# Retention's plain products and the merge's product as seven products of quarter blocks, with block sums on VectorE and GpSimd

**Trace summary.** One profiled execution on the slowest core, in us unless ns is written; L12 is line 12 of the kernel. 1 busy time (PEld: TensorE's weight loads), 2 busy tenths in 40 slices (PEclk: granted clock), 3 DMA queues, 4 the chain that ended last, 5 costly groups with the idle time before them and its releaser, 6 DMA issues.

```text
span 1913.7 us, 22236 instructions
## 1 busy us (share of the span) xinstructions
PE 1777.1 (93%) x7308; PEld 931.3 (49%) x7309; DVE 532.6 (28%) x1226; ACT 376.2 (20%) x690; POOL 171.3 (9%) x376
## 2 busy tenths in 40 slices
PE   7998998999989989999999999999999988898886
PEld 6644333867533348657765484444443323233232
DVE  7834202787430032421573130010140000000002
ACT  3343211223231120141321000111041110110101
POOL 0210221000012200000000000000001110110110
PEclk9899999999989989999999999999999999999998
DMA  9006599474439964324313434331458999999995
GB/s 378 26 1 265 236 420 418 172 292 188 166 114 414 422 268 165 135 99 153 122 54 144 159 149 153 155 132 55 176 199 357 422 422 422 422 422 422 422 422 236
DMA packets 70731, 468.88 MB, mean 245 GB/s; under 512 B 7880, under 2 KB 12656, under 8 KB 15360
## 3 DMA queue, kind: packets, MB, share of 16 engines
q1 hardware_dynamic: 66304, 457.56, 58.9%
q10 hardware_dynamic: 4352, 10.35, 1.5%
HBM read 466.82 MB, written 1.06 MB: 244 GB/s over the span
## 4 chain that ended last, share of the span: by engine, by line
PE 72%; DMA 17%; DVE 6%; ACT 2%; issue 2%; SPq 0%; POOL 0%; ACTq 0%; DVEq 0%; POOLq 0%
PE bank L255 18%; DMA ring_sb<-stream 17%; PE bank L268 14%; PE bank L2866 11%; PE bank L1828 4%; PE bank L2909 4%; PE bank L2876 4%; PE bank L2803 2%; PE bank L301 2%; PE bank L1027 1%; PE bank L2106 1%; PE bank L589 1%; PE bank L1017 1%; PE bank L1463 1%; PE bank L607 0%
## 5 line engine op out<-in xcount | busy, mean ns | idle before, releaser
L2866 PE MATMUL bank<-ring_sb,scratch_sb 128*64 128x512 f32 x1536 | 345.8, 597 | 56.0 <-DMA ring_sb<-stream 49.8
L268 PE MATMUL bank<-xT_sb,ring_sb 128*128 128x256 f32 x1216 | 264.5, 379 | 0.0
L2866 PEld LDWEIGHTS bank<-ring_sb,scratch_sb 128*64 128x64 f32 x1536 | 115.1, 137 | 282.0 <-issue 273.2
L268 PEld LDWEIGHTS bank<-xT_sb,ring_sb 128*128 128x128 f32 x1216 | 230.6, 190 | 33.6 <-issue 2.5
L255 PE MATMUL bank<-ring_sb,xT_sb 128*128 128x512 f32 x416 | 179.4, 592 | 0.0
L255 PE MATMUL bank<-ring_sb,scratch_sb 128*128 128x512 f32 x384 | 170.5, 606 | 7.3 <-ACTq L2470 3.9
L2909 PE MATMUL bank<-ring_sb,scratch_sb 128*64 128x512 f32 x768 | 171.9, 596 | 0.0
L3027 DVE TENSOR_TENSOR scratch_sb<-scratch_sb,bank 128x256 f32<-128x256 f32 (+1 forms) x32 | 17.7, 554 | 407.6 <-PE bank L2866 280.9
L255 PEld LDWEIGHTS bank<-ring_sb,xT_sb 128*128 128x128 f32 x416 | 78.9, 190 | 97.7 <-issue 97.3
L2876 PE MATMUL bank<-scratch_sb 128*128 128x512 f32 x256 | 123.7, 606 | 0.0
L255 PEld LDWEIGHTS bank<-ring_sb,scratch_sb 128*128 128x128 f32 x384 | 74.2, 194 | 100.2 <-issue 92.3
(11 more groups left out here) (412 smaller groups left out, 1588.4 us busy)
## 6 DMA issues: line engine op xcount, KB each, us to landing
ring_sb<-stream SPq DMA_DIRECT2D x432, 1024.0 KB, 11.3
rows_sb<-rows ACTq DMA_DIRECT2D x12, 512.0 KB, 4.7
xT_sb<-xT SPq DMA_DIRECT2D x2, 512.0 KB, 7.4
x_sb<-x SPq DMA_DIRECT2D x1, 1024.0 KB, 19.7
scratch_sb<-bias_by_distance ACTq DMA_DIRECT2D x1, 1024.0 KB, 5.2
out<-x_sb ACTq DMA_DIRECT2D x2, 512.0 KB, 2.6
scratch_sb<-decay ACTq DMA_DIRECT2D x1, 768.0 KB, 5.2
small_sb<-small SPq DMA_DIRECT2D x1, 640.0 KB, 10.8
```

What stands on the lines that cost most here:

```text
L268: mm = pe.matmul(t[:, m * SEQ:(m + 1) * SEQ], w[:, k % 4, n0:n0 + P], actT[:, k, :], start=k == 0, stop=k == kt - 1)
L2866: mm = pe.matmul(t[e * TILE:(e + 1) * TILE, :], self.xs[e][:, kk, :], ws[e][:, k, :], start=kk == 0, stop=kk == KT - 1, skip_group_check=True)
```

**Starting point.**

| what | value |
|---|---|
| three executions | 1907.45, 1908.48, 1912.69 us, median 1908.48 us |
| profiled execution | span 1913.7 us |
| TensorE busy | 1777.1 us (93%) |
| VectorE busy | 532.6 us (28%) |
| ScalarE busy | 376.2 us (20%) |
| GpSimd busy | 171.3 us (9%) |
| HBM | 245 GB/s over the span; slices 31 to 39 of 40 at 422 GB/s |
| share of the chain that ended last | TensorE 72%, DMA 17%, VectorE 6% |

**Reference program.**

```python
# h: (256, 1024); cv, cg: (256, 2048); gc: (256, 1024)
cv, cg, gc = h @ w_v, h @ w_g, h @ w_gc
o_c = silu(cg) * rmsnorm(retention(rot(cq), rot(ck), cv))     # 4 heads of 512 values
merged = sigmoid(ga)*(o_a @ w_branch_a) + sigmoid(gb)*(o_b @ w_branch_b) \
       + sigmoid(gc)*(o_c @ w_branch_c)                       # w_branch_c: (2048, 1024)
x = x + gt1 * (merged @ w_out)                                # w_out: (1024, 1024)
h2 = rmsnorm(x, norm2_g) * (1 + sc2) + sh2                    # then the experts: hier_moe_2(h2)
```

**Modification.** A product of 256 tokens by 1024 columns is split into two blocks of tokens, two of rows of the weights and two of columns. It was eight products of blocks, and is now seven: sums of the activations' blocks (S1 to S4) are made once for each operand, sums of the weights' blocks in place in the ring's slots (one on GpSimd, then T2, T4 and T1 on VectorE), partial results are kept by ScalarE, and VectorE joins them into three of the four quarters. Two such products replace the four of v, two the four of g, and one each stands for the gate, the branch's output (with twice the rows) and the merge. One slot of the ring is lent to the sums of the activations until the gate is done. The merge's first quarter product stands ahead of its last transposition, and its chunks are finished in another order.

```diff
+    def borrow_slot(self):
+
+        s = self.order.pop(0)
+        return s, self.released[self.last[s]]
+
+    def hand_back(self, s, key):
+
+        b, k = self.T.jobs[key]
+        self.lent[s] = (self.T.ready[b], k + 1)
+        self.order.append(s)
...
+class ActSums:
+
+
...
+    def block(self, i, h):
+        return self.actT[:, h * self.half:(h + 1) * self.half, i * P:(i + 1) * P]
+
+    def add(self, eng, steps, j):
+
+        S, A = self.home, self.block
+        out = S[:, j, :, :]
+        if j == self.S3:
+            steps(eng.tensor_tensor(out, A(0, 0), A(1, 0), ALU.subtract))
+        elif j == self.S1:
+            steps(eng.tensor_tensor(out, A(1, 0), A(1, 1), ALU.add))
+        elif j == self.S2:
+            steps(eng.tensor_tensor(out, S[:, self.S1, :, :], A(0, 0), ALU.subtract))
+        else:
+            steps(eng.tensor_tensor(out, A(0, 1), S[:, self.S2, :, :], ALU.subtract))
+        eng.sem_inc(self.net.sem("acts_summed"), 1)
...
+class Seven:
+
+
+
+
+
+
+
...
+        net.n_sevenths += 1
+        us = [net.next_unit() for _ in range(kt // 2)]
+        q = kt // 8
+        self.B00, self.B10, self.B01, self.B11 = (us[n * q:(n + 1) * q] for n in range(4))
+        net.sevenths[key] = self
...
+    def quarter(self, pe, bank, units, act, first, last):
+
+        half = self.kt // 2
+        for k in range(half):
+            w = self.net.slot(units[k // 4]).rearrange("p (k n) -> p k n", k=4)
+            mm = pe.matmul(bank[:, :], act(k), w[:, k % 4, :], start=first and k == 0, stop=k == half - 1,
+                           skip_group_check=True)
+        return mm
...
+    def run(self, pe, name, banks=range(BANKS)):
+
+        net, T, key = self.net, self.net.T, self.key
+        parts, snaps = net.sem("part_ready"), net.sem("part_kept")
+        wide, down = net.sem("pool_summed"), net.sem("weights_summed")
+        if name == "P1":
+            for u in self.B00:
+                net.await_unit(pe, u)
+            self.Y = T.open(pe, (key, "Y"), banks)
+            self.quarter(pe, self.Y, self.B00, self.block(0, 0), True, False).then_inc(parts, 1)
+        elif name == "P7":
+            pe.wait_ge(wide, self.n + 1)
+            act = self.summed(pe, ActSums.S3)
+            self.W = T.open(pe, (key, "W"), banks)
+            self.quarter(pe, self.W, self.B01, act, True, False).then_inc(parts, 1)
+        elif name == "P2":
+            for u in self.B10:
+                net.await_unit(pe, u)
+            pe.wait_ge(snaps, self.count("P1"))
+            T.close((key, "Y"), self.quarter(pe, self.Y, self.B10, self.block(0, 1), False, True))
+        elif name == "P3":
+            for u in self.B11:
+                net.await_unit(pe, u)
+            act = self.summed(pe, ActSums.S4)
+            self.Z = T.open(pe, (key, "Z"), banks)
+            self.quarter(pe, self.Z, self.B11, act, True, False).then_inc(parts, 1)
+        elif name == "P6":
+            pe.wait_ge(down, 3 * self.n + 1)
+            act = self.summed(pe, ActSums.S2)
+            X = T.open(pe, (key, "X"), banks)
+            T.close((key, "X"), self.quarter(pe, X, self.B00, act, True, True))
+            net.release(self.B01, (key, "X"))
+        elif name == "P5":
+            pe.wait_ge(down, 3 * self.n + 3)
+            pe.wait_ge(snaps, self.count("P3"))
+            act = self.summed(pe, ActSums.S1)
+            T.close((key, "Z"), self.quarter(pe, self.Z, self.B11, act, False, True))
+            net.release(self.B11, (key, "Z"))
+        elif name == "P4":
+            pe.wait_ge(down, 3 * self.n + 2)
+            pe.wait_ge(snaps, self.count("P7"))
+            T.close((key, "W"), self.quarter(pe, self.W, self.B10, self.block(1, 1), False, True))
+            net.release(self.B00 + self.B10, (key, "W"))
+
+    def run_all(self, pe, names=("P1", "P7", "P2", "P3", "P6", "P5", "P4")):
+        for name in names:
+            self.run(pe, name)
...
+    def first_sum(self, pool):
+
+        net = self.net
+        for u in self.B01 + self.B11:
+            net.await_unit(pool, u)
+        for a, b in zip(self.B01, self.B11):
+            net.po(pool.tensor_tensor(net.slot(a), net.slot(b), net.slot(a), ALU.subtract))
+        pool.sem_inc(net.sem("pool_summed"), 1)
+
+    def sum(self, dve, name):
+
+        net, T = self.net, self.net.T
+        if name == "T2":
+            dve.wait_ge(net.sem("pool_summed"), self.n + 1)
+            dve.wait_ge(net.sem("part_ready"), self.count("P1"))
+            into, one, two, op = self.B00, self.B00, self.B01, ALU.add
+        elif name == "T4":
+            T.take(dve, (self.key, "Y"))
+            into, one, two, op = self.B10, self.B10, self.B00, ALU.subtract
+        else:
+            dve.wait_ge(net.sem("part_ready"), self.count("P3"))
+            into, one, two, op = self.B11, self.B11, self.B00, ALU.subtract
+        for o, a, b in zip(into, one, two):
+            net.dv(dve.tensor_tensor(net.slot(o), net.slot(a), net.slot(b), op))
+        dve.sem_inc(net.sem("weights_summed"), 1)
...
+    def keep_part(self, act, name):
+
+        net = self.net
+        bank, out = {"P1": (self.Y, self.C[2]), "P7": (self.W, self.C[3]), "P3": (self.Z, self.C[1])}[name]
+        act.wait_ge(net.sem("part_ready"), self.count(name))
+        net.ac(act.activation(out, bank[:, :], ACT.Copy))
+        act.sem_inc(net.sem("part_kept"), 1)
...
+    def join_parts(self, dve):
+
+        net, s, C, key = self.net, self.net.dv, self.C, (self.key, "X")
+        dve.wait_ge(net.sem("part_kept"), self.count("P3"))
+        s(dve.tensor_tensor(C[3], C[3], C[1], ALU.subtract))
+        t = net.T.take(dve, key)
+        s(dve.tensor_tensor(C[2], C[2], t[:, :], ALU.add))
+        net.T.free(dve, key)
+        s(dve.tensor_tensor(C[3], C[3], C[2], ALU.add))
+
+    def finish(self, dve, q):
+
+        net, s, C = self.net, self.net.dv, self.C
+        key = (self.key, "W" if q == 2 else "Z")
+        t = net.T.take(dve, key)
+        s(dve.tensor_tensor(C[q], C[2 if q == 1 else q], t[:, :], ALU.add))
+        if q != 1:
+            net.T.free(dve, key)
+        dve.sem_inc(net.sem("quarter_out"), 1)
...
-            net.product(pe, ("ret_v", b), net.xT)
-        for b in range(4):
-            net.product(pe, ("ret_g", b), net.xT)
+        quarters = lambda dst, b: [dst[:, i, (2 * b + c) * 512:(2 * b + c + 1) * 512] for i in range(NT) for c in range(2)]
+        for b in range(2):
+            Seven(net, ("ret_v", b), sums, quarters(self.vv, b)).run_all(pe)
+        for b in range(2):
+            Seven(net, ("ret_g", b), sums, quarters(self.g, b)).run_all(pe)
+        gate = Seven(net, ("ret_gate", 0), sums, [self.gate[2 * c + i] for i in range(NT) for c in range(2)])
+        low, high = range(4), range(4, 8)
         pe.wait_ge(self.s("rotated"), 8)
...
                 T.close(("ret_S", h), mm)
             if h >= 1:
...
                         mm = pe.matmul(t[:, :], A[:, SEQ:TRI], self.vv[:, 1, vs], start=False, stop=True)
                     T.close(("ret_o", g, i), mm)
-                self.gate_part(pe, g // 2, g % 2)
+                for name in self.BESIDE[g]:
+                    gate.run(pe, name, high)
+        net.hand_back(self.lent, (("ret_gate", 0), "Z"))
         for n in range(4):
             for i in range(NT):
...
-        pe.wait_ge(self.s("oT_kept"), 8)
-        self.tensor_branch(pe, self.catT, kt=16)
+        pe.wait_ge(self.s("oT_kept"), self.base("oT_kept") + 8)
+        temps = [self.g[:, 0, c * 512:(c + 1) * 512] for c in range(3)]
+        self.out_sums = ActSums(net, self.catT, self.vv.rearrange("p i d -> p (i d)"), 16)
+        Seven(net, "ret_out", self.out_sums, [None] + temps, 16).run_all(pe)
...
-                s(act.activation(self.vv[:, i, b * 512:(b + 1) * 512], t[:, :], ACT.Copy))
-                T.free(act, (("ret_v", b), i))
-                act.sem_inc(self.s("v_kept"), 1)
-        for b in range(4):
-            for i in range(NT):
-                t = T.take(act, (("ret_g", b), i))
-                s(act.activation(self.g[:, i, b * 512:(b + 1) * 512], t[:, :], ACT.Silu))
-                T.free(act, (("ret_g", b), i))
+        for b in range(2):
+            v = net.sevenths["ret_v", b]
+            v.keep_part(act, "P1")
+            v.keep_part(act, "P7")
+            v.keep_first(act)
...
                 s(act.activation(self.ta, t[:, :], ACT.Square, accum_out=self.small[:, j:j + 1]))
                 act.sem_inc(self.s("squares"), 1)
-            self.keep_gate(act, h // 2, h % 2)
+            if h == 0:
+                gate.keep_part(act, "P1")
+                gate.keep_part(act, "P7")
+            elif h == 1:
+                gate.keep_first(act, ACT.Sigmoid)
+                gate.keep_part(act, "P3")
         for n in range(4):
             for i in range(NT):
...
                 act.sem_inc(self.s("oT_kept"), 1)
+        for q in (1, 3, 2):
+            gate.out_ready(act, q)
```

(233 more changed lines are left out.)

15 lines of the change are left out of this document (8 added, 7 removed).

**Estimate beforehand.** TensorE was taken to set the time where the change acts, the experts behind being bound by the stream. 28.0 us removed, less 4.2 given back, plus 1.6 filled, saves about 25 us: 1883 us predicted, 1876 to 1894.

**Effect.** Faster: a run takes 1.1% less time than it did.

The changed kernel takes 1889.63 us (median of 4 executions, 1884.26 to 1894.16) against 1910.59 us (median of 4, 1907.45 to 1914.54): a ratio of 0.9885 with a 95% interval of 0.9858 to 0.9913, so about 22 us (1.15% of 1910.59) are saved. The profiled execution took 1894.16 us (span 1892.4 us), the slowest of the four.

The account below looks back on a forecast made before the run.

Parts of the forecast that it names:

- 28.0 us of removed matmuls: One eighth of the matmuls of v and g, gate, output and merge removed from TensorE: together 28.0 us.
- 4.2 us given back at the merge's end: Second norm's matmuls start about 8 us behind the merge's last product, where before 3.8 us: 4.2 us given back.
- 1.6 us of idle time filled: The merge's first quarter product, ahead of the last transposition, fills about 1.6 us of idle TensorE.
- The main cause: TensorE sets the time where the change acts; one eighth of these matmuls is removed, together 28.0 us.
- 13.8 us had been forecast: Products of v and g, 110.0 us before: one eighth of their matmuls removed, 13.8 us.
- the sums do hide: Per seven products, about 11 us of VectorE sums against 24 us of TensorE; TensorE should not wait.
- The strongest way to a slower kernel: GpSimd and VectorE delay each other, sums stretch fourfold, VectorE sets the pace at some 30 us per seven products: about 1922 us.
- 3.5 us for its matmuls: Merge, 27.7 us before: one eighth of its matmuls removed, 3.5 us.
- 8 us had been reckoned: Merge's end: VectorE's 11.4 us after P5 against P4's 3.4 us; second norm's matmuls start about 8 us after the last product.
- 7.2 us had been forecast: Product of the output, 58.0 us before: one eighth of its matmuls removed, 7.2 us.
- the 25 us predicted: Net gain over the whole change: 28.0 - 4.2 + 1.6, about 25 us.
- time saved ahead of the experts moves the end: The experts are bound by the stream, but their phase starts when TensorE reaches it, so time saved earlier moves the end.

**Why the prediction was right, and where its terms were off.**

The prediction was 1883 us (1876 to 1894), from 28.0 us of removed matmuls, less 4.2 us given back at the merge's end, plus 1.6 us of idle time filled. The kernel took 1889.63 us, 22 us less by the ratio of 0.9885 (17 to 27 us by its interval).

**The main cause was right: TensorE paces the changed stretch, and one eighth of its matmuls there is gone.** With the first of the seven quarter products computed twice, so that there are eight again beside all the new sums and joins, the kernel took 1913.89 us, 1.0009 times the time of before (0.9994 to 1.0024). The gain hangs on the number of matmuls. By stages, v with g and the heads with the gate came back to the time of before (109.87 and 43.01 us against 109.87 and 43.00); the output stayed 1.4 us under it and the merge went 3.3 us above it (38.58 against 35.32 us). The products of v and g are the plainest part: 109.87 us became 96.13 us, 13.74 us less, where 13.8 us had been forecast; made plain again they took 109.87 us, and the kernel 1899.24 us.

**Beside v, g and the gate the sums do hide, as forecast.** It was argued that VectorE's third sum of weights, which must lie between the fourth quarter product in order (P3) and the sixth (P5), fits under the fifth (P6): 2.3 against 3.4 us. The group of these sums shows 2292 ns each, and no quarter product of v, g or the gate was preceded by idle time. VectorE was busy for 108.2 us more in all, most of it where it had stood idle. The Trainium skill, "GPSIMD Engine Reference", section "3.1 Elementwise — side-by-side cycle accounting", states 2293 ns for VectorE and 4497 ns for GpSimd for such an addition of 2048 float32 values; the trace agrees, with 2.29 us, and 4.51 and 4.52 us for GpSimd's first two sums, which began while VectorE stood idle.

**The strongest way to a slower kernel did appear, but off the path.** It was feared that GpSimd and VectorE hold each other up fourfold. They do: in the output's product three additions of 1024 values took 3.98, 5.30 and 5.30 us beside GpSimd's sums, and 1.23, 1.23 and 1.22 us when those sums were left out. GpSimd's timeline of the changed kernel:

```profile
1186.05 5.30 POOL L455 TENSOR_TENSOR ring_sb<-ring_sb 128x2048 f32<-128x2048 f32 x1 [33.32 <-DMA ring_sb<-stream]
...
1297.91 9.97 POOL L455 TENSOR_TENSOR ring_sb<-ring_sb 128x2048 f32<-128x2048 f32 x2 [6.46 <-DMA ring_sb<-stream]
1308.12 5.21 POOL L455 TENSOR_TENSOR ring_sb<-ring_sb 128x2048 f32<-128x2048 f32 x1 [0.24 <-POOL ring_sb L455]
```

For v, g and the gate GpSimd adds once in 24 to 38 us, at 1186.05 for instance, 0.9 us before one sum of VectorE ends (1184.69 to 1186.98 us) and done at 1191.35 us, before the next begins (1191.48 us), and no product of TensorE waited for either. Only at the output did it cost something: the second quarter product waited 1.30 us for GpSimd, whose first sum could start only when the last unit had landed, whose load began when the gate's last product ended. Without GpSimd's work the output's stretch was 48.18 us instead of 49.74. The prediction had left this wait out. Even this price was not paid on top of every other delay: with the merge plain the granted clock was 0.66 from 1293 to 1298 us, the first quarter product ran longer, TensorE did not wait for GpSimd, and the stretch was 49.64 us all the same.

**The merge was sized a little too well.** It was given 3.5 us for its matmuls, 1.6 us for the idle time filled, less 4.2 us: 0.9 us. It saved 0.03 us (35.32 to 35.29 us): in the two traces the matmuls gave 3.4 us and the idle time 1.4 us, and the end took 4.7 us. VectorE's timeline behind the sixth of the merge's seven quarter products (P5), which ended at about 1372.6 us:

```profile
1372.74 0.69 DVE L505 TENSOR_TENSOR scratch_sb<-scratch_sb,bank 128x512 f32<-128x512 f32 x1 [1.91 <-PE bank L386]
...
1381.47 0.69 DVE L2900 TENSOR_TENSOR x_sb<-x_sb,scratch_sb 128x512 f32<-128x512 f32 x1
1383.05 0.22 DVE L1907 TENSOR_SCALAR stat_sb<-stat_sb 128x1 f32<-128x1 f32 x1 [0.89 <-ACTq L1945]
1384.05 0.29 DVE L1918 TENSOR_SCALAR scratch_sb<-ident_sb,stat_sb 128x128 f32<-128x128 f32 x1 [0.78 <-POOLq L2012]
```

TensorE ends its last quarter product near 1376.1 us (the next row starts at 1379.14 after 3.08 us of idle time), and the second norm's matmuls (of the second tile of tokens) start 8.5 us later (3.8 us before), where 8 us had been reckoned. With four of VectorE's operations left out there the stretch fell from 35.3 to 32.03 us, with the same matmuls: VectorE's chain sets this end, and it takes back what the quarter product saves. With the merge plain again the kernel took 1886.38 us, the same within the intervals.

**The output saved 8.10 us where 7.2 us had been forecast, and a low clock before had a part in it.** The 7.2 us were an eighth of the 58.0 us that this product took in the trace of before, and there TensorE's clock was low behind the wait of 3.87 us ahead of it. The windows of TensorE's trace before (busy us of PE, PEld, DVE, ACT and POOL with counts, then the granted clock, the DMA share and GB/s):

```profile
1310.00:1315.00 5.00, 3.91 (x5) 1.85 (x6) 0.00 (x0) 0.74 (x2) 0.00 (x0) 0.50 0.37 139
1315.00:1320.00 5.00, 5.00 (x10) 2.01 (x10) 0.00 (x0) 0.00 (x0) 0.00 (x0) 0.82 0.00 0
```

At 0.50, the lower of its two levels (1.2 GHz), and then 0.82, the 128 records of before took 57.84 us, where 128 at the pitch of v and g (109.87 / 256 = 0.429 us) take 54.9. In the changed kernel's trace the clock stayed at 1.00 from 1299 to 1314 us. Taken at full clock on both sides the output saves 54.9 - 49.7 = 5.2 us, and the changed stretches together 13.7 (v and g) + 3.4 (heads with the gate) + 0.6 (transposed output) + 5.2 + 0.0 (merge), about 23 us, against the 25 us predicted. On that account the forecast was 2 us too high, by the wait for GpSimd (1.3 us) and the merge (0.9 us). As the traces stand the same stretches saved 25.9 us, and the measured gain of 17 to 27 us does not decide between the two. If the kernel before has the low clock every time, the shorter wait is part of the gain; if not, it was luck. One trace of before cannot tell.

**That time saved ahead of the experts moves the end came out as argued.** They took 476.36 us before and 476.66 us after, with 421 to 422 GB/s in slices 32 to 39 of 40 in both traces.

**The router's 1.9 us and the 6.3 us ahead of v are in no term of the prediction.** The code of both is the same. The start of the q product, 1095.44 us before and 1101.70 us here, lay between 1090.37 and 1095.74 us in five variants of the changed kernel that each put back or left out one part, so the 6.3 us are put down to this execution. In the router's stretch it is otherwise. Before, it took 33.09 us, and an operation of VectorE began 0.07 us behind one of GpSimd and took 2.83 us; after, it began 0.08 us ahead of it and took 0.75 us, and another, off TensorE's path, was held up. The changed kernel and the five variants all had 31.2 to 31.6 us there. So these 1.9 us may come with the change each time, by a shift of 0.15 us between two engines; that the order of arrival causes it was not tried, and of the kernel before there is one trace.

**What to carry to other kernels.**

Where one engine is busy without a gap, work moved from it to idle engines paid at full price here, as long as each moved step had a stretch of the busy engine to hide under; look for the step with the shortest such stretch (here the third sum under P6). At the end of a phase, where nothing was left to hide under, the same trade gave nothing: in the traces the merge's joins took back all that its removed matmuls and filled idle time saved. To see what a gain hangs on, put back the work alone and keep all the overhead.

**What the runs showed of the hardware.**

An operation of VectorE on two operands in SBUF that starts while GpSimd runs an addition there does not slow down, it waits for the whole of it. In the changed kernel VectorE's additions of 1024 values ended at 1303.51, 1308.96 and 1314.41 us; GpSimd's sums ended at 1307.88 (second) and 1313.33 us (third), so the last two came 1.08 us behind them, nearly their whole 1.23 us. It holds the other way too: GpSimd's sums took 5.2 to 5.4 us instead of 4.51 where one began while VectorE's addition of two operands in SBUF was running. The Trainium skill, "GPSIMD Engine Reference", section "8. Key points", says that GpSimd shares its SBUF interfaces with VectorE and contends with instructions that have two SBUF inputs; the trace agrees, with 5.30 against 1.23 us. With one operand in PSUM VectorE was not held up. In the changed kernel GpSimd added from 1120.54 to 1125.05 us, and of VectorE's two rows here the first, which reads a bank, took the 0.69 us that it takes elsewhere, and the second, with both operands in SBUF, 1.15 us instead of 0.43, ending 0.28 us behind GpSimd:

```profile
1123.34 0.69 DVE L2722 TENSOR_TENSOR scratch_sb<-bank,scratch_sb 128x512 f32<-128x512 f32 x1
1124.18 1.15 DVE L2724 TENSOR_TENSOR scratch_sb<-scratch_sb 128x256 f32<-128x256 f32 x1
```

TensorE's clock behind a wait of the same length came out differently from run to run. Ahead of the output's product the wait was 2.99 us in the changed kernel, and the granted clock then 1.00; with the first quarter product computed twice the wait was 2.99 us as well, and the clock 0.66 from 1310 to 1315 us. Of five runs with a wait of 2.98 or 2.99 us there, two had the low clock, and it cost them 1.5 to 1.6 us; with v and g plain, behind 3.28 us, it cost 3.1 us. Single stretches of a trace that begin with a wait are therefore uncertain by some 1.5 to 3 us.
